# Gathering an expert's token rows from three bf16 parts in place of fp32 rows

**Profiler page.** How to read it: one execution, slowest core, us unless ns; L and a number is a source line. 1 busy time by engine, 2 the same in 40 slices (tenths; PEclk the granted TensorE clock), 3 DMA queues, 4 the chain that set the end, 5 groups by cost and what they waited for, 6 DMA issues and landing times.

```text
span 1233.1 us, 17064 instructions
## 1 busy us (share of the span) xinstructions
PE 1190.8 (97%) x6726; PEld 603.5 (49%) x6726; DVE 356.4 (29%) x848; ACT 228.5 (19%) x473; POOL 99.1 (8%) x98
## 2 busy tenths in 40 slices
PE   5889989999999999999999999999999999999996
PEld 5879778874443444434444444444444443444442
DVE  5977775762111111111111111111111111111112
ACT  4665445551000000000000000000000000000002
POOL 3323213640000000000000000000000000000000
PEclk9989999999999999999999999999999999999999
DMA  8333333469999999999999999999999999999991
GB/s 294 113 114 138 137 120 138 154 250 380 409 423 424 420 420 427 428 428 429 428 427 427 426 427 428 428 429 427 423 427 429 426 426 426 429 426 429 426 428 68
DMA packets 46225, 439.53 MB, mean 356 GB/s; under 512 B 7042, under 2 KB 7124, under 8 KB 21620
## 3 DMA queue, kind: packets, MB, share of 16 engines
q1 hardware_dynamic: 45920, 438.57, 85.7%
q0 software_dynamic: 144, 0.52, 0.1%
q10 hardware_dynamic: 132, 0.04, 0.0%
HBM read 438.08 MB, written 1.05 MB: 356 GB/s over the span
## 4 chain that ended last, share of the span: by engine, by line
PE 90%; DVE 5%; ACT 3%; issue 1%; DMA 0%; POOL 0%; ACTq 0%; DVEq 0%; POOLq 0%
PE bank L870 36%; PE bank L942 18%; PE bank L853 10%; PE bank L862 5%; PE bank L591 4%; PE bank L594 4%; PE bank L592 4%; PE bank L879 3%; PE bank L886 3%; PE bank L932 1%; PE bank L921 1%; ACT wh L978 1%; DVE wl L1279 1%; DVE reg_x L1421 1%; PE bank L715 1%
## 5 line engine op out<-in xcount | busy, mean ns | idle before, releaser
L870 PE MATMUL bank<-ring,reg_s 128*64 128x512 f32 x2048 | 453.8, 595 | 0.7 <-ACT reg_s L978 0.7
L870 PEld LDWEIGHTS bank<-ring,reg_s 128*64 128x64 f32 x2048 | 141.3, 137 | 305.5 <-issue 305.4
L942 PE MATMUL bank<-last_slots,reg_s 128*64 128x512 f32 x1024 | 226.8, 595 | 0.0
L1640 DVE TENSOR_SCALAR reg_a<-bank 128x512 f32<-128x512 f32 x32 | 22.1, 692 | 645.8 <-PE bank L870 645.8
L942 PEld LDWEIGHTS bank<-last_slots,reg_s 128*64 128x64 f32 x1024 | 70.7, 137 | 153.9 <-issue 153.9
L978 ACT ACTIVATE reg_s<-bank 128x128 f32<-128x128 f32 (+8 forms) x144 | 57.3, 421 | 402.0 <-PE bank L942 245.0
L853 PE MATMUL bank<-reg_s,reg_c 128*128 128x64 f32 x1024 | 127.9, 278 | 0.0
L853 PEld LDWEIGHTS bank<-reg_s,reg_c 128*128 128x128 f32 x1024 | 125.6, 196 | 1.6 <-DVE reg_s L1626 0.8
L591 PE MATMUL bank<-uh,wh 128*128 128x272 f32 (+1 forms) x352 | 105.6, 300 | 8.2 <-DVE wl L1279 8.2
L1174 ACT ACTIVATE reg_a<-reg_a 128x512 f32<-128x512 f32 x32 | 20.1, 629 | 488.6 <-DVE reg_a L1640 488.6
L594 PE MATMUL bank<-uh,wl 128*128 128x272 f32 (+1 forms) x352 | 101.6, 289 | 0.0
(11 more groups left out here) (257 smaller groups left out, 748.2 us busy)
## 6 DMA issues: line engine op xcount, KB each, us to landing
ring<-in_w_gate_up_dram SPq DMA_DIRECT2D x128, 2048.0 KB, 12.0
last_slots<-in_w_down_dram SPq DMA_DIRECT2D x64, 2048.0 KB, 9.7
ring<-in_w_in_dram SPq DMA_DIRECT2D x11, 2048.0 KB, 7.9
ring<-in_w_out_dram SPq DMA_DIRECT2D x4, 2048.0 KB, 8.2
reg_x<-in_x_dram SPq DMA_DIRECT2D x2, 512.0 KB, 3.9
reg_x<-in_x_dram SPq DMA_DIRECT2D x1, 1024.0 KB, 11.2
out_dram<-reg_c SPq DMA_DIRECT2D x2, 512.0 KB, 2.7
reg_c<-in_ffn_norm_w_dram SPq DMA_DIRECT2D x1, 512.0 KB, 10.5
```

The source lines that it names most:

```text
L870: last = mm(bk[up][half * SLOTS:(half + 1) * SLOTS, :], xg[:, k, :], w[:, k % 2, up * D + half * 512:up * D + (half + 1) * 512], start=Fal ...
L942: last = mm(bk[2][half * SLOTS:(half + 1) * SLOTS, :], actT[:, j, i - 4, :], w[:, j, half * 512:(half + 1) * 512], start=False, stop=(i == ...
```

**Starting point.**

| | us |
|---|---|
| median of 3 runs | 1235.05 (1234.52 to 1237.59) |
| profiled execution, its own time | 1234.86 |
| span of its trace | 1233.1 |
| PE busy in the span | 1190.8 (97%) |
| DVE busy / ACT busy | 356.4 (29%) / 228.5 (19%) |
| L853 (gather) PE busy, 1024 recorded matmuls | 127.9 |
| HBM read | 438.08 MB |

**Reference program.**

```python
D_MODEL = 1024; SEQ = 256; N_EXPERTS = 32; TOP_K = 4; D_FF = 1024
def moe_ffn(t, w_router, b_router, w_gate_up, b_gate_up, w_down, b_down):
    logits = (t @ w_router + b_router).astype(jnp.float32)
    top_logits, top_idx = lax.top_k(logits, TOP_K)
    gates = jax.nn.softmax(top_logits, axis=-1)
    ...  # rows of t sorted by expert into blocks
    def expert_block(args):
        xb, e = args
        hgu = xb @ w_gate_up[e] + b_gate_up[e]
        gate, up = jnp.split(hgu, 2, axis=-1)
        gate = jnp.minimum(gate, SWIGLU_LIMIT)
        up = jnp.clip(up, -SWIGLU_LIMIT, SWIGLU_LIMIT)
        act = gate * jax.nn.sigmoid(SWIGLU_ALPHA * gate)
        return ((up + 1.0) * act) @ w_down[e] + b_down[e]
    ...
    return jnp.einsum('nk,nkd->nd', gates.astype(t.dtype), y)
# in reference(): h = h + moe_ffn(rms_norm(h, ffn_norm_w), ...); return rms_norm(h, final_norm_w)
```

**Modification.** The fp32 gather stays for expert 0 (`gather_rows`, with `pick_rows`, scaled by `root`). While expert 0 is at work, ScalarE and VectorE split the normalised rows (`xw` times `root`) into three bf16 parts whose sum is the fp32 row: the rounded row, the rounded rest, and the rest of that. For the other experts the gather adds three bf16 products for each fp32 product of before, with an unscaled one-hot `pick` in bf16. ScalarE reads the number that decides on more sweeps after the first sweep and no longer ahead of it.

```diff
--- before.py
+++ after.py
@@ -200,6 +200,8 @@
         xw = reg_c[:, 0:2 * D].rearrange("p (t n) -> p t n", t=2)
         ffnw = reg_c[:, 2 * D:3 * D]
         bgu = reg_v[0:2 * NE, 0:D]
+        parts = reg_r[:, :].bitcast(BF16).rearrange("p (i t n) -> p i t n", i=3, t=2)
+        rests = reg_m[:, 2 * D:4 * D].rearrange("p (t n) -> p t n", t=2)
         is_choice = reg_a[:, 0:2 * TOPK * NE].rearrange("p (c n) -> p c n", n=NE)
         squares = reg_a[:, 0:2048].rearrange("p (i n) -> p i n", i=4)
         bdn = reg_q[0:2 * NE, 0:512]
@@ -211,7 +213,8 @@
         yS = reg_s[:, 1024:1536]
         gT = reg_s[:, 1536:1792]
         pg = reg_s[:, 1792:2048].rearrange("p (t s) -> p t s", t=2)
-        pick = reg_s[:, 2176:2304].rearrange("p (t s) -> p t s", t=2)
+        pick_rows = reg_s[:, 2176:2304].rearrange("p (t s) -> p t s", t=2)
+        pick = reg_s[:, 2048:2112].bitcast(BF16).rearrange("p (t s) -> p t s", t=2)
         esel = reg_s[0:2 * NE, 2112:2176]
         wr = tmp[:, 0, :].rearrange("p (k n) -> p k n", k=KC)
         before = tmp[:, 1, 0:P // 2].bitcast(BF16)
@@ -336,6 +339,9 @@
         rank_t = sem("rank_t")
         table_v = sem("table_v")
 
+        pick_rows_v = sem("pick_rows_v")
+        part_a = sem("part_a")
+        part_v = sem("part_v")
         pick_v = sem("pick_v")
         gath_t = sem("gath_t")
         xg_a = sem("xg_a")
@@ -846,12 +852,21 @@
             mm(bk[3][:, 2 * NE:3 * NE], ones_b[:, :], chosen[:, 0, :], start=True, stop=False)
             mm(bk[3][:, 2 * NE:3 * NE], ones_b[:, :], chosen[:, 1, :], start=False, stop=True).then_inc(rank_t, 1)
 
-            def gather(ks, bank=3):
+            def gather_rows(ks, bank=3):
 
                 for k in ks:
                     for t in range(2):
-                        last = mm(bk[bank][:, k * SLOTS:(k + 1) * SLOTS], feature_rows(xw[:, t, :], k), pick[:, t, :],
+                        last = mm(bk[bank][:, k * SLOTS:(k + 1) * SLOTS], feature_rows(xw[:, t, :], k), pick_rows[:, t, :],
                                   start=(t == 0), stop=(t == 1))
+                return last
+
+            def gather(ks, bank=3):
+
+                for k in ks:
+                    for t in range(2):
+                        for i in range(3):
+                            last = mm(bk[bank][:, k * SLOTS:(k + 1) * SLOTS], feature_rows(parts[:, i, t, :], k), pick[:, t, :],
+                                      start=(t == 0 and i == 0), stop=(t == 1 and i == 2))
                 return last
 
             def combine(marks=()):
@@ -921,7 +936,8 @@
                     last = tr(bk[2][:, t * P:(t + 1) * P], pg[:, t, :], ident[:, :])
                 last.then_inc(pg_t, 1)
                 if not final:
-                    pe.wait_ge(pick_v, e + (p * NE + 2))
+                    pe.wait_ge(pick_v, e + (p * NE + 1))
+                    pe.wait_ge(part_v, 4)
                 for part in range(2):
                     if not final:
                         last = gather(range(4 * part, 4 * part + 4))
@@ -953,13 +969,18 @@
                 pe.wait_ge(late_in, 4 * 16)
                 pe.wait_ge(esel_v, p * NE + 1)
                 gate_up_bias()
-                pe.wait_ge(pick_v, p * NE + 1)
-                gather(range(2), 2).then_inc(first_t, 1)
+                if isinstance(p, int):
+                    first_gather = gather_rows
+                    pe.wait_ge(pick_rows_v, 1)
+                else:
+                    first_gather = gather
+                    pe.wait_ge(pick_v, p * NE)
+                first_gather(range(2), 2).then_inc(first_t, 1)
                 pe.wait_ge(table_v, 1)
-                gather(range(2, 4))
+                first_gather(range(2, 4))
                 pe.wait_ge(xg_a, p * NE + 1)
                 gate_up_chunk(0, p, 0)
-                gather(range(4, KC)).then_inc(gath_t, 1)
+                first_gather(range(4, KC)).then_inc(gath_t, 1)
                 with pe.Fori(0, NE - 1) as e:
                     one_expert(e, p, False)
                 one_expert(NE - 1, p, True)
@@ -1163,6 +1184,14 @@
 
             table_for(ACT.Sigmoid)
 
+            def split_rows():
+
+                for t in range(2):
+                    a.activation(parts[:, 0, t, :], xw[:, t, :], ACT.Copy, scale=root[:, t:t + 1]).then_inc(part_a, 1)
+                for t in range(2):
+                    act.wait_ge(part_v, t + 1)
+                    copy(parts[:, 1, t, :], rests[:, t, :]).then_inc(part_a, 1)
+
             def gathered(part, bank, mark):
 
                 ks = (slice(0, 2), slice(2, KC))[part]
@@ -1186,6 +1215,8 @@
                 gathered(0, 2, xg_a)
                 act.wait_ge(gath_t, p * NE + 1)
                 gathered(1, 3, xg_rest)
+                if isinstance(p, int):
+                    split_rows()
                 with act.Fori(0, NE - 1) as e:
                     one_expert(e, p, False)
                 one_expert(NE - 1, p, True)
@@ -1193,8 +1224,8 @@
                 if not isinstance(p, int):
                     act.wait_ge(done_t, p + 1)
 
+            sweep(0)
             count = most_chosen(act)
-            sweep(0)
             more_sweeps(act, count, sweep)
             table_for(ACT.Sqrt)
 
@@ -1620,12 +1651,28 @@
                 dve.wait_ge(table_v, 1)
                 v.tensor_copy(most[:, :], ssx[:, 10:11]).then_inc(table_v, 1)
 
+            def build_first_pick():
+
+                for t in range(2):
+                    last = v.tensor_scalar(pick_rows[:, t, :], slot_no[:, 0, :], rank[:, t, 0:1], root[:, t:t + 1],
+                                           ALU.is_equal, ALU.mult)
+                last.then_inc(pick_rows_v, 1)
+
             def build_pick(expert):
 
                 for t in range(2):
-                    last = v.tensor_scalar(pick[:, t, :], slot_no[:, 0, :], rank[:, t, bass.ds(expert, 1)], root[:, t:t + 1],
-                                           ALU.is_equal, ALU.mult)
+                    last = v.tensor_scalar(pick[:, t, :], slot_no[:, 0, :], rank[:, t, bass.ds(expert, 1)], None, ALU.is_equal)
                 last.then_inc(pick_v, 1)
+
+            def split_rows():
+
+                for t in range(2):
+                    dve.wait_ge(part_a, t + 1)
+                    v.scalar_tensor_tensor(rests[:, t, :], xw[:, t, :], root[:, t:t + 1], parts[:, 0, t, :],
+                                           ALU.mult, ALU.subtract).then_inc(part_v, 1)
+                for t in range(2):
+                    dve.wait_ge(part_a, t + 3)
+                    v.tensor_tensor(parts[:, 2, t, :], rests[:, t, :], parts[:, 1, t, :], ALU.subtract).then_inc(part_v, 1)
 
             def one_expert(e, p, final):
 
@@ -1665,10 +1712,12 @@
                     dve.wait_ge(done_t, p)
                     v.memset(yS, 0.0).then_inc(ys_a, 1)
                     select_bias(0)
-                build_pick(0)
+                    build_pick(0)
                 if isinstance(p, int):
+                    build_first_pick()
                     gates_and_most()
                     dve.wait_ge(gates_v, 1)
+                    split_rows()
                 with dve.Fori(0, NE - 1) as e:
                     one_expert(e, p, False)
                 one_expert(NE - 1, p, True)
```

More of the change, by code:

```diff
@@ L847, in _ @@
             mm(bk[3][:, 2 * NE:3 * NE], ones_b[:, :], chosen[:, 1, :], start=False, stop=True).then_inc(rank_t, 1)
+            def gather_rows(ks, bank=3):
+                for k in ks:
+                    for t in range(2):
+                        last = mm(bk[bank][:, k * SLOTS:(k + 1) * SLOTS], feature_rows(xw[:, t, :], k), pick_rows[:, t, :],
+                                  start=(t == 0), stop=(t == 1))
+                return last
             def gather(ks, bank=3):
@@ L852, in gather @@
                     for t in range(2):
-                        last = mm(bk[bank][:, k * SLOTS:(k + 1) * SLOTS], feature_rows(xw[:, t, :], k), pick[:, t, :],
-                                  start=(t == 0), stop=(t == 1))
+                        for i in range(3):
+                            last = mm(bk[bank][:, k * SLOTS:(k + 1) * SLOTS], feature_rows(parts[:, i, t, :], k), pick[:, t, :],
+                                      start=(t == 0 and i == 0), stop=(t == 1 and i == 2))
                 return last
```

**Effect.** The kernel now needs 1.3% less time.

The changed kernel takes 1221.28 us in the median (1217.02 to 1222.61, 4 runs); the kernel before, run beside it, 1236.32 us (1234.52 to 1240.63). The medians are 15.0 us apart; the ratio is 0.9867, 95% interval 0.9831 to 0.9904, which of 1236.32 us is 16.4 us (11.9 to 20.9). The profiled execution took 1217.02 us (span 1215.3), against 1234.86 (span 1233.1) before. It was the fastest of the four, 4.1 us ahead of the next, so what its trace says of 17.8 us is said of that execution.

The account below looks back on a forecast made before the run. The prediction took the weight stream, already at about 427 GB/s, to bound the kernel: 14.7 us of slack plus 1.5 us give 16.2 us, so 1235.05 - 16.2 = 1219 us, 8 in 10 between 1211 and 1226.

Parts of the forecast that it names:

- 30 to 40 ns a bf16 product: Gather on TensorE: estimated time per 64-column bf16 product, so 48 products take 1.4 to 1.9 us an expert.
- 0.4 us of waiting for VectorE: After the gather: the first transposes wait about 0.4 us for VectorE's product.
- a cycle shorter by about 1.5 us: TensorE's own cycle per expert shrinks by about 1.5 us, 31 times, 46 us in all.
- 1189 us if nothing else bound it: Whole kernel: the time if TensorE's shorter cycle counted in full, 46 us off.
- 2.2 us off the gather: Gather on TensorE: some 2.2 us an expert would go when bf16 products replace two fp32 stretches of 1.99 us.
- The worst case: Gather: a bf16 product with a fresh tile costs 124 ns like an fp32 pass, about 1296 us; slower 0.04.
- off the path, and nothing: Expert 0: making the parts, about 7 us, fits VectorE's and ScalarE's 10 us idle; the moved count costs nothing visible.
- TensorE gains for some ten experts and then waits in each: Mixture of experts: TensorE runs ahead for some ten experts, then waits for weights in each expert.
- 14.7 us of slack at the last chunk: Last down projection: from the weights' end at 1204.6 us to its second half's start at 1219.3, 14.7 us.
- 1.5 us of an earlier end of the stream: Weight stream: the last chunk lands about 1.5 us earlier because expert 0 frees its chunks that much earlier.
- the stream has no pauses to give: Weight stream, about 427 GB/s at share 1.01: it can't follow TensorE; the last chunk gains at best about 1.5 us.

**Why the prediction was right, and where its sum was not.**

**The main cause.** The forecast was 1219 us, 16.2 us off; measured are 1221.28 us, 15.0 off by the medians and 16.4 by the ratio. The bf16 gather takes 1.6 us off TensorE's work for each expert, worth 50.6 us over the kernel, but the weights came no faster than about 428 GB/s in any of the kernels, and the kernel before already asked for 427. So the change pays until the lead of the weights over their use is spent, some 12 us, plus a few microseconds by which the stream ends earlier. Shown: with a sixth of the bytes not loaded, the changed kernel takes 1186.03 us, while the kernel before stays at 1236.59; with all bytes loaded the change gives 1221.28 us against 1236.32; and with two of the three bf16 parts left out of the gather, so with still less work for TensorE, it stays at 1221.36.

**TensorE's cycle.** Forecast: 30 to 40 ns a bf16 product, 0.4 us of waiting for VectorE, a cycle shorter by about 1.5 us, and 1189 us if nothing else bound it. Measured: 36 ns, 0.40 us, 29.47 - 27.84 = 1.63 us, and 1186.03 us. The forecast's own terms, 2.2 us off the gather less 0.4 of waiting, make 1.8 and not the 1.5 that it went on with. By start times the transposes come 1.26 us after the first half of the gather begins (298.33 to 299.59 us), where the second half, without a wait, needs 0.70, so the wait costs 0.56 us and the gain ends between the two. The worst case, a bf16 product as dear as a recorded fp32 matmul (124 ns, 1.99 us for 16), did not come. The Trainium skill says under "TensorE: Matmul & The Clock Gate", section "Weight-path perf modes", that weights are loaded in a faster way when there are 128 of them and they are not fp32, also with steps of up to 1,024 elements between columns; the trace fits this, 36 ns against 124 with the weights 2 elements apart, though no run here parts the load from the product.

**The split of the rows and the count.** Forecast: off the path, and nothing. ScalarE's and VectorE's passes ran from 285.30 to 291.4 us and VectorE's next work for expert 0's activation began at 296.46, so they hid. With the count moved alone the kernel took 1236.41 us against 1236.55.

**The stream as the cap.** Forecast: TensorE gains for some ten experts and then waits in each. In the changed kernel's trace the first wait for weights ends at 573.9 us, in the eleventh expert, and there are 43 of them, 23.5 us in all. From then on a chunk lands 25.2 us after its issue (the median), nearly all the time that a slot has between two uses: a cycle of 29.4 less the 3.65 us in which the slot is read, 25.7. The Trainium skill gives, in "DMA: Bandwidth & Descriptors", section "Where 436 GB/s comes from", a ceiling of 435 GB/s for the 16 ports into the on-chip memory, and has loads from HBM bound at about 358; the measured 428 is just under the first and above the second, and the measurement decides. What holds the stream at 428 no run here shows.

**The step that was mis-sized.** The sum was 14.7 us of slack at the last chunk plus 1.5 us of an earlier end of the stream. The first term was too large and the second too small, so that the sum came near is in part luck. Here are the last chunk's issue and landing and TensorE's first load from it, before and after (in the windows: us, busy us of PE, PEld, DVE, ACT and POOL with counts, granted clock, DMA share, GB/s):

```profile
L493 SPq DMA_DIRECT2D last_slots<-in_w_down_dram x1: 332/332/332, 1195.7 to 1195.7; - x1
...
DMA to landing us min/median/max: 10.9/10.9/10.9
...
1218.72 0.14 PEld L942 LDWEIGHTS bank<-last_slots,reg_s 128*64 128x64 f32 x2 [0.28 <-issue]
...
1205.00:1206.00 1.00, 1.00 (x8) 0.31 (x6) 0.00 (x0) 0.00 (x0) 0.00 (x0) 1.00 0.08 33
```
```profile
L499 SPq DMA_DIRECT2D last_slots<-in_w_down_dram x1: 332/332/332, 1176.0 to 1176.0; - x1
...
DMA to landing us min/median/max: 24.5/24.5/24.5
...
1200.57 0.14 PEld L958 LDWEIGHTS bank<-last_slots,reg_s 128*64 128x64 f32 x2 [0.29 <-DMA last_slots<-in_w_down_dram]
```

First, the slack. The forecast placed the end of the stream at 1204.6 us, as if it ran at its full rate to the last byte, and the use at 1219.3. In fact the rate tapers, with 33 GB/s left from 1205 to 1206, and the last chunk landed at 1195.7 + 10.9 = 1206.6. TensorE begins to load it at 1218.72. So the slack was 12.1 us. After, the landing is at 1176.0 + 24.5 = 1200.5 and the load at 1200.57, so all of it is spent. The last real wait stands one step ahead, at the last gate and up chunk: before, it landed at 1196.1 and was first used at 1208.9; after, it landed at 1190.6 and was used at 1190.69, after a wait of 0.54 us.

Second, the last landing moved by 6.1 us (1206.6 to 1200.5) and not by 1.5. Of these, 0.8 us are there because in that execution the experts began 0.8 us earlier, by code that the change doesn't touch; 1.6 us come from expert 0's shorter cycle, as forecast; and 3.7 us are what the forecast put at nothing with its words that the stream has no pauses to give. It has none, but it ran a little slower before. The kernel before and the changed one, between 340 and 1190 us (columns as above):

```profile
340.00:490.00 150.00, 150.00 (x788) 60.69 (x786) 24.02 (x65) 11.94 (x26) 0.00 (x0) 1.00 1.01 424
490.00:1190.00 700.00, 700.00 (x3662) 286.46 (x3660) 114.86 (x310) 53.85 (x119) 0.00 (x0) 1.00 1.01 427
```
```profile
340.00:490.00 150.00, 148.03 (x902) 52.95 (x900) 23.42 (x65) 11.35 (x25) 0.00 (x0) 1.00 1.01 429
490.00:1190.00 700.00, 667.59 (x4080) 232.75 (x4074) 112.05 (x310) 54.47 (x120) 0.00 (x0) 1.00 1.01 428
```

That is 0.75 MB more in the first window and 0.7 in the second, which at 428 GB/s is 1.8 and 1.6 us, most of the 3.7. Over the whole, a stream paced by TensorE can't pass what TensorE asks for, 12.58 MB in 29.47 us or 427 GB/s, and the changed kernel asks for 12.58 MB in 27.84 us, or 452. Why the rate before was only 424 in the first window, with the share at 1.01, no run shows. 12.1 + 6.1 = 18.2 us earlier, less 0.4 us in the last stretch, is the profiled 17.8; without the 0.8 us ahead of the experts it is 17.0.

**What to carry to other kernels.**

When two resources are near full, work out what each would give alone, and take the smaller gain: here 50 us on TensorE, some 16 on the stream. The lead of the prefetch can be spent once: it is the time from the landing of the last chunk to its first load by TensorE, and both are read from the trace, not worked out from a mean rate. To see whether a stream that is always busy is the limit, load less of it: with a sixth of the bytes left out the time stood still in the kernel before and fell by 35 us in the changed one.

**What the runs showed that was not expected.**

A DMA share of 1.01 doesn't say that the stream binds: the kernel before had it and lost nothing to the stream, nor gained anything when the share went down to 0.86.

The stretch ahead of the experts varies between executions of the same code. The second of the five small bf16 products ahead of them began at 275.96 to 281.68 us in the six profiles. From it to the end of the span it was 956.3, 956.4 and 956.4 us in the three kernels with the fp32 gather (the kernel before, the same with a sixth of the bytes left out, and the same with the reading of the count moved), 939.3 in the changed one and 906.3 in the changed one with a sixth of the bytes left out. The 956 us repeats within 0.1 us; the 939.3, and so the difference of 17.0 us over the experts, rests on one profile. The changed kernel's three other executions took 1221.10 to 1222.61 us; where their 4 to 6 us more lie is open, as no trace of them was kept.

In the kernel whose gather adds only the first of the three bf16 parts, the granted clock fell in the last down projection, after a stretch of transposes and waits with TensorE busy 2.91 of 4 us (windows, columns as above):

```profile
1200.00:1204.00 4.00, 2.91 (x16) 0.94 (x12) 3.06 (x8) 1.01 (x2) 0.00 (x0) 1.00 1.00 426
1204.00:1208.00 4.00, 4.00 (x14) 1.16 (x12) 0.00 (x0) 0.00 (x0) 0.00 (x0) 0.59 0.13 53
```

The same 32 products took 8.78 us in place of 7.09, which is 1.7 of the 2.6 us by which that profile's stretch of experts (941.9 us) was longer than the changed kernel's. A mean of 0.59 over 4 us is mostly the lower level, 1.2 GHz. The changed kernel's own profile shows 1.00 there. What made it fall in the one and not in the other was not tried.
